# Transposes of the identity on TensorE inside two attention preparations

## What was changed

TensorE gets transposes of the 128x128 identity whose results nobody reads. In `mla_prepare`, from the second block of tokens on, 14, 14 and 20 of them stand between the transposes of the queries and those of the keys, behind a wait for the copy of what bank 6 held. In `nsa_prepare`, 48 of them stand behind the scores, ahead of the wait for the softmax.

```diff
@@ mla_prepare
+    WARM = (14, 14, 20)
@@ mla_prepare, TensorE
                 for i, (src, ready) in enumerate((q, q, k, k)):
+                    if i == 2 and t >= 1:
+                        pe.wait_ge(heads_copied, 4 * (t - 1) + 3)
+                        for _ in range(WARM[t - 1]):
+                            nc.tensor.transpose(m.bank[:, 6, 0:P], m.ident[:], m.ident[:])
                     pe.wait_ge(ready, t + 1)
                     if t >= 1:
                         pe.wait_ge(heads_copied, 4 * (t - 1) + i + 1)
@@ nsa_prepare
+    WARM = 48
@@ nsa_prepare, TensorE
             last.then_inc(score_done, 1)
+            for _ in range(WARM):
+                nc.tensor.transpose(m.bank[:, KC, 0:P], m.ident[:], m.ident[:])
             pe.wait_ge(scaled, 1)
             pe.wait_ge(k_copied, TB)
             pe.wait_ge(vc_copied, 1)
```

## The program it belongs to

```python
def mla_attention(c_q, c_kv, k_r, q_norm, w_uq, kv_norm, w_ukv, gain_q, gain_k, pos):
    q = (rms_norm(c_q, q_norm) @ w_uq).reshape(B, S, MLA_HEADS, MLA_NOPE + MLA_ROPE)
    kv = (rms_norm(c_kv, kv_norm) @ w_ukv).reshape(B, S, MLA_HEADS, MLA_NOPE + MLA_V)
    ...
    q = rms_norm(q, gain_q)
    k = rms_norm(k, gain_k)
    q = jnp.concatenate([q[..., :MLA_NOPE], rope(q[..., MLA_NOPE:], pos)], axis=-1)
    k = jnp.concatenate([k[..., :MLA_NOPE], rope(k[..., MLA_NOPE:], pos)], axis=-1)
    return causal_attention(q, k, v).reshape(B, S, MLA_HEADS * MLA_V)

def nsa_attention(...):
    q = rope(rms_norm(q_in.reshape(B, S, NSA_HEADS, hd), q_gain), pos)
    ...
    k_cmp = rope(rms_norm(compress(cmp_k_in, cmp_pos_k, cmp_wk1, cmp_wk2), k_gain), ends)
    v_cmp = compress(cmp_v_in, cmp_pos_v, cmp_wv1, cmp_wv2)
    s_cmp = jnp.einsum('bqgrd,bngd->bgrqn', q, k_cmp) * scale
    p_cmp = masked_softmax(s_cmp, ends[None, :] <= pos[:, None])
    ...
```

## Baseline

| what | before |
|---|---|
| median of three runs | 5136.88 us (5131.32 to 5139.67) |
| the profiled execution's own time | 5154.76 us |
| its span | 5152.9 us |
| TensorE busy with matmuls | 4429.6 us (86%) |
| VectorE busy | 2705.3 us (53%) |
| ScalarE busy | 1464.1 us (28%) |
| GpSimd busy | 1147.8 us (22%) |
| mean granted TensorE clock | 0.942 of full speed |

### Its profile

The page is one execution under the profiler, slowest core; times in us unless marked ns, Lnnn a source line. Parts: engine busy times, 40 slices in busy tenths (PEclk is TensorE's granted clock), DMA queues, the critical chain, the costliest instruction groups (busy, mean ns, idle before and its releaser), DMA issues. The chain is left out here.

```text
span 5152.9 us, 55048 instructions
## 1 busy us (share of the span) xinstructions
PE 4429.6 (86%) x19408; PEld 3121.7 (61%) x19408; DVE 2705.3 (53%) x4849; ACT 1464.1 (28%) x2612; POOL 1147.8 (22%) x1177
## 2 busy tenths in 40 slices
PE   7999888999999998889999996989566776777677
PEld 6888656878878886568788783877322222222222
DVE  4434566444344345574443337655656656666563
ACT  3222444232232224452322213323221112211211
POOL 0000103000000001030000000001466666666665
PEclk9999889999999998799999997889799999899999
DMA  3223002222322220012223220002699999999998
GB/s 120 98 82 108 17 1 74 81 98 98 98 90 98 90 96 29 1 56 96 86 98 102 75 77 1 1 17 90 237 364 363 372 361 365 359 360 367 363 364 318
DMA packets 199930, 795.24 MB, mean 154 GB/s; under 512 B 23728, under 2 KB 24240, under 8 KB 186544
## 3 DMA queue, kind: packets, MB, share of 16 engines
q0 software_dynamic: 147456, 536.94, 27.4%
q1 hardware_dynamic: 52272, 255.77, 14.9%
HBM read 790.52 MB, written 2.10 MB: 154 GB/s over the span
## 5 line engine op out<-in xcount | busy, mean ns | idle before, releaser
L3362 PE MATMUL bank<-arena 128*128 128x512 f32 x2016 | 1026.2, 639 | 414.7 <-DMA arena<-peer_v,arena 274.1
L109 PE MATMUL bank<-arena_rounded,weights_rounded 128*128 128x512 f32 (+1 forms) x3072 | 1203.1, 392 | 17.2 <-DVE weights_rounded L1685 6.5
L111 PE MATMUL bank<-arena_rounded,weights_rounded 128*128 128x512 f32 (+1 forms) x3072 | 1198.8, 390 | 0.0
L3362 PEld LDWEIGHTS bank<-arena 128*128 128x128 f32 x2016 | 359.7, 196 | 1077.3 <-DMA arena<-peer_v,arena 624.4
L110 PE MATMUL bank<-h_t_rounded,weights_rounded 128*128 128x512 f32 x1872 | 729.9, 390 | 0.0
L109 PEld LDWEIGHTS bank<-arena_rounded,weights_rounded 128*128 128x128 f32 x3072 | 577.9, 188 | 144.1 <-issue 9.4
L111 PEld LDWEIGHTS bank<-arena_rounded,weights_rounded 128*128 128x128 f32 x3072 | 577.7, 188 | 124.1
L3326 POOL DMA_INDIRECT arena<-peer_v,arena x512 | 484.7, 947 | 345.3 <-issue 163.7
L3326 POOL DMA_INDIRECT weights<-peer_u,arena x512 | 488.1, 953 | 280.1 <-issue 153.5
L3386 ACT ACTIVATE arena<-const_sb,arena 128x128 f32<-128x128 f32 x504 | 175.2, 393 | 1125.7 <-issue 457.4
L110 PE MATMUL bank<-arena_rounded,weights_rounded 128*128 128x512 f32 (+1 forms) x1200 | 469.6, 391 | 0.0
(11 more groups left out here) (497 smaller groups left out, 6011.9 us busy)
## 6 DMA issues: line engine op xcount, KB each, us to landing
weights<-ffn_wi SPq DMA_DIRECT2D x80, 1024.0 KB, 4.8
weights<-ffn_wo SPq DMA_DIRECT2D x88, 512.0 KB, 3.6
weights<-merge_w SPq DMA_DIRECT2D x48, 768.0 KB, 4.3
weights<-w_in_tok SPq DMA_DIRECT2D x12, 1488.0 KB, 6.4
weights<-w_in_fm SPq DMA_DIRECT2D x30, 512.0 KB, 3.6
arena<-ffn_wi SPq DMA_DIRECT2D x8, 1024.0 KB, 7.5
arena<-w_in_qk SPq DMA_DIRECT2D x16, 512.0 KB, 3.8
weights<-w_out SPq DMA_DIRECT2D x16, 512.0 KB, 4.5
```

The lines of the kernel that those rows point to most:

```text
L109: nc.tensor.matmul(out, left[0], right[0], start=start, stop=False)
L111: return nc.tensor.matmul(out, left[1], right[0], start=False, stop=stop)
L3362: last = nc.tensor.matmul(m.bank[:, PE_BANK[t % 2] + b, :], diagonal[:, n, :], row_v[n][:, b * SEQ:(b + 1) * SEQ], start=False, stop=stop)
```

## Timing with the edit

The edit hardly moved the run time (+0.2%).

| | before | after |
|---|---|---|
| median of 34 runs | 5132.06 us | 5147.68 us |
| lowest to highest | 5122.36 to 5145.99 us | 5116.91 to 5155.69 us |
| ratio, 95% interval | | 1.002 (1.0012 to 1.0029) |
| the profiled execution's own time | 5154.76 us | 5147.07 us |
| its span | 5152.9 us | 5145.2 us |

The two profiled executions stand in the wrong order: that of before is slower than every one of its 34 timed runs, that of after lies at its median. So these two traces show what the change does at each place, but not, by their ends, what it is worth. The medians lie 15.6 us apart (0.3%), the means 10.4 us (0.2%): seven of the 34 executions after took 5116.91 to 5133.12 us, the other 27 at least 5138.50.

A forecast was written before the change was run, and what follows sets the result against it. No DMA binds: the preparations are engine-to-engine chains with TensorE pauses, the attentions bound by TensorE at half clock. Path and overfill +6, turns -6, attentions -9 sum to -9 us, about 5128 us, range 5110 to 5142.

The forecast's parts named there:

- The transposes of the first preparation stand in the path: First preparation: the last block's 20 transposes delay its end, the second block's 14 the next projection; 2.5 us per layer, 5 in all.
- The 48 of the second preparation fill its pause and halve the 32 turns: Second preparation: 10.1 us of transposes overfill a 9.74 us pause, costing 1 in all; turns drop from 6.59 to about 3.5.
- The first attention saves up to 12 us if the clock stays up, the second 9: Both attentions: a clock staying up over the stage change saves up to 21 us; under half, 9, is counted.
- The way to the other side: First preparation: clock stays at half, 34 transposes put 7 us in each layer's path, about 5152 us; slower by over 0.2%: 0.11.

## Looking back

### Why the prediction was wrong

The forecast was 5128 us, 9 us faster than the 5136.88 us then known; measured were 5147.68 us, against 5132.06 us for the kernel before over 34 runs each, a ratio of 1.002 (1.0012 to 1.0029). The time lies outside the forecast range of 5110 to 5142.

**The main cause, as far as it is shown.** The transposes do keep TensorE's clock up through the first attention, but the low clock comes all the same, and earlier: it falls about 7 us into the second preparation, on that stage's dense matmuls, instead of about 22 us into it, near its long wait. In the early place half clock lengthens the 64 matmuls of the compression from 7.36 to 11.83 us, while the wait of 9.75 us stays as long. With the last stage left out, an early fall made the second preparation 53.26 us long instead of 44.57, with the 48 added transposes 50.6. Between the traced executions of the kernel before and of the whole change in that form, this cost 12.1 us over two layers and took back the 12.6 us that the first attention had gained; 4.5 us of transposes in the path of the first preparation and 5.7 us in the second attention and the stages behind it came on top.

Over the ten traces taken of the kernel before, the change, its halves and parts of it (two layers each), the first attention ran through at full clock, about 47.3 us long, in ten layers, and in eight of these the early fall followed; where a stretch at half clock lay on it, and it took 49 to 57 us, the early fall followed in two of ten.

The medians show that the loss hangs on the transposes of the first preparation, and that it arises ahead of the last stage. With these alone the kernel took 5144.72 us against 5122.20, and with the last stage left out 3665.39 against 3642.13; the whole change in that form took 3658.15. That the early fall accounts for all of it is not shown: of the 16.0 us between 3642.13 and 3658.15 the traces, less 2.8 us gained in other stages, place 6.9.

**Step by step.**

- *The transposes of the first preparation stand in the path, 2.5 us per layer.* Right: that stage took 2.1 and 2.3 us longer with the whole change. But this was not what made it slow: with the 28 of the earlier blocks alone the kernel, without its last stage, took 3636.60 us against 3642.13. In that trace the last block's turns ran at full clock (1.95 us against 3.65 in the first trace of before), and the stage was shorter, 44.99 us against 46.14.
- *The 48 of the second preparation fill its pause and halve the 32 turns, 6 us over two layers, less 1.* In the whole change the turns took 3.68 instead of 6.59 us, as forecast, and the 48 did not overfill the pause: the clock rose while they ran, they took 7.8 to 8.0 us, and 1.8 us or more of the wait was left. There they give back part of the early fall, from 53.26 to 50.6 us. Alone, however, they did not hold the clock: it fell again on the turns, which took 5.35 us, and the kernel moved by nothing measurable (ratio 1.0004, 0.9995 to 1.0012).
- *The first attention saves up to 12 us if the clock stays up, the second 9, of which I count under half.* The first attention saved 4.7 and 7.8 us, 12.6 in all, so that bound was met. The second saved nothing: in the trace of the whole change without the last stage it still had 20.5 us at half clock near its start in each layer, and with the last stage it was 2.8 us shorter in layer one and 2.9 us longer in layer two.
- *The step that failed is the one that was not written down: that a stage the change speeds up leaves the clock of the next one as it was.* I priced every half-clock stretch as something that can only be taken away, and of the second preparation only its end, the pause and the 32 turns; a half clock on its dense part stood in the sum at nothing. It measured 12.1 us over two layers, net of what the 48 transposes give back there. The early fall was there to be seen: before had it in layer two, where that stage took 53.26 us against 44.58 in layer one. Priced by that pair, 8.7 us per layer, and taking the kernel before to have it in neither layer, it adds 17.4 us; with the first attention's gain at 12 and the second's at zero, the sum is +6 - 6 - 12 + 17.4, or 5 us slower. On top of it the traces without the last stage show 5.7 us over both layers in the second attention and the stages behind it.
- *The way to the other side, a clock that stays at half while the transposes stand in the path, 5152 us.* The time is near 5147.68, but by luck: the clock rose, and the path cost 4.5 us over two layers, not 14.

**What I read the wrong way.** The time of the profiled execution of before, 5154.76 us, lies above all its 34 timed runs. Held against the profiled execution of after, 5147.07 us, it would have shown a gain. The second trace of before (5141.17 us, against 5118.66 to 5133.36 in the runs beside it) and that of the kernel without its last stage (3651.30 us, the slowest of five) are of long executions too, so what the kernel before does in a typical one stands in no trace, and the two early falls of ten counted above are those of long executions. Where the stage ahead of the last begins, the four traces without any of the first preparation's transposes stand at 3544 to 3557 us and the four with all of them at 3546 to 3561: single traces do not show the loss. With the last stage left out, the loss is in the medians (16.0 us); where the kernel before saves the 9.2 us that the traces do not place is open.

### What to carry to other kernels

Work added to hold the clock up in one stage has to be priced over the stages behind it: a low clock that is pushed off a stage may come back on the next, and what counts is whether it lies on dense work or on a wait. Before trusting such a gain from one trace, compare medians of many runs, and cut the kernel off behind the stage in question, so that the rest's spread doesn't hide where the time goes.

### What the runs showed of the hardware

The granted clock fell while TensorE was densely busy. In the kernel with the first preparation's transposes and without the last stage, matmuls and weight loads were each 3.84 of 4 us busy in the stretch where it fell (646.5 us), and they stayed at 4.00 of 4 us from 648 to 656 with the clock at 0.50, 1.2 GHz. It stayed at half for 44.4 us, through dense work and the wait behind it. The Trainium skill, page "TensorE: Matmul & The Clock Gate", section "What's actually happening", lists the low clock as the state of an idle engine and the high one as that of a busy one. The traces agree for the 48 transposes in the pause (in the whole change without the last stage the clock rose at 680.2 us, while they ran) and differ for the 64 matmuls of the compression, which were back to back and ran at half. What about this work let the clock fall was not tried.

When the clock rises and falls is not fixed by the kernel. Over the twenty layers traced it fell 6.8 to 7.1 us into the second preparation in ten and 19.3 to 22.5 us into it in the other ten, 37.5 to 78.5 us behind its last rise. The kernel before had the second preparation at 53.26 us in layer two in two traces and, without its last stage, at 44.57 in a third. The Trainium skill says in the same section of that page that the gate's own beat does not start anew with a kernel, which agrees with this, though no run here sets it.
